# First mixer of a four-layer model on one core: convolution sums moved from GpSimd to VectorE, with silus, rotary and scaled values at other levels

## What was changed

The three sums of a convolution are done by VectorE, each as one multiply-and-add that reads a shifted view of the padded tile, the tap's weight and the running sum, and writes the sum back (`conv`). ScalarE writes only the first tap. The spare tiles go, with the waits on them. GpSimd keeps the masks and the two copies of the diagonal.

In VectorE's queue the multiply-and-adds of the next head are spread over levels 2 to 5 by the table `CONVS_AT` (pairs of tensor, 0 for q, 1 for k, 2 for v, and tap). The rotary of k goes from level 3 to level 4, and the scaled values "vb", with the product and the memset beside them, from level 4 to level 3. ScalarE's silus of k, q and v go to levels 4, 5 and 6, and the load of the Ln and Exp tables from level 5 to level 6. PE's instructions are the same, in the same order.

```diff
--- before.py
+++ after.py
@@ -254,7 +254,6 @@
     k.pj = take("pj", [P, KEYS])
     k.mg, k.mrot, k.k_sq = [take(n, [P, T]) for n in ("g", "rot", "k_sq")]
     k.q_sq = k.sq2[:, 1, :]
-    k.taps = [take("tap", [P, T])[:], k.pj[:, 0:T], k.pj[:, T:2 * T]]
     k.dec, k.decb, k.expg = [take(n, [P, T]) for n in ("dec", "decb", "expg")]
     k.invT = take("invT", [P, T])
     k.decd, k.um, k.xs, k.inv, k.invTd = [take(n, [P, TC * HALF]) for n in ("decd", "um", "xs", "inv", "invTd")]
@@ -340,6 +339,7 @@
 
 
 CONV_ORDER = (1, 0, 2)
+CONVS_AT = {2: ((1, 0), (1, 1)), 3: ((1, 2), (0, 0), (0, 1)), 4: ((0, 2), (2, 0)), 5: ((2, 1), (2, 2))}
 
 
 def head_shares(hd):
@@ -1069,12 +1069,7 @@
         act.wait_ge(*dve_done.at("fill", UNIT["mix", hd, CONV_ORDER.index(j)]))
         if hd >= 2:
             act.wait_ge(*dve_done.at("o", hd - 2))
-        if (hd, j) != (0, CONV_ORDER[0]):
-            act.wait_ge(*k.pool_done.at("conv", *((hd, 1) if j == 0 else (hd, 0) if j == 2 else (hd - 1, 2))))
-        act.activation(dst[:], k.mpad[j][:, 3:], ACT.Copy, scale=vcol("gdn_conv", w0 + 3)).then_inc(*mark())
-        for s in range(3):
-            act.activation(k.taps[s], k.mpad[j][:, s:s + T], ACT.Copy,
-                           scale=vcol("gdn_conv", w0 + s)).then_inc(*mark("taps", hd, j))
+        act.activation(dst[:], k.mpad[j][:, 3:], ACT.Copy, scale=vcol("gdn_conv", w0 + 3)).then_inc(*mark("tap", hd, j))
 
     act.wait_ge(*unit_done.at(UNIT["mix", 0, 1]))
     w_split()
@@ -1109,7 +1104,7 @@
     def silu(hd, which):
         j, x = {"q": (0, k.mq), "k": (1, k.mk), "v": (2, k.mv)}[which]
         x = x[hd % 2][:]
-        act.wait_ge(*k.pool_done.at("conv", hd, j))
+        act.wait_ge(*dve_done.at("mix_conv", hd, j, 2))
         act.activation(x, x, ACT.Silu).then_inc(*mark("silu", hd, which))
         if which != "v":
             act.wait_ge(*now())
@@ -1152,12 +1147,9 @@
             fill.part(share[3])
             if following and lev < 4:
                 taps(hd + 1, CONV_ORDER[lev - 1])
-            if following and lev == 4:
-                silu(hd + 1, "k")
-                silu(hd + 1, "q")
-            if following and lev == 5:
-                silu(hd + 1, "v")
-            if lev == 5:
+            if following and lev >= 4:
+                silu(hd + 1, "kqv"[lev - 4])
+            if lev == LEVELS - 1:
                 ln_exp_tables()
             if following and lev == LEVELS - 1:
                 norm_root(hd + 1, "k")
@@ -1563,7 +1555,7 @@
             return
         u, hd, n = UNIT[name], name[1], name[2]
         if hd > 0 and n < 3:
-            dve.wait_ge(*act_done.at("taps", hd - 1, CONV_ORDER[n]))
+            dve.wait_ge(*dve_done.at("mix_conv", hd - 1, CONV_ORDER[n], 2))
         if hd > 0 and n == 3:
             dve.wait_ge(*act_done.at("gate", hd - 1))
         if hd > 0 and n == 4:
@@ -1574,6 +1566,13 @@
         scaled(k.mix_lands[n], bank[BANK[name]][:], "fill", u)
         w_low()
 
+    def conv(hd, j, s):
+        dst, w0 = (k.mq, k.mk, k.mv)[j][hd % 2], hd * 4 + j * 16
+        dve.wait_ge(*act_done.at("tap", hd, j))
+        dve.wait_ge(*now())
+        dve.scalar_tensor_tensor(dst[:], k.mpad[j][:, s:s + T], vcol("gdn_conv", w0 + s), dst[:], ALU.mult,
+                                 ALU.add).then_inc(*mark("mix_conv", hd, j, s))
+
     dve.wait_ge(*unit_done.at(UNIT["ba",]))
     scaled(k.mrot[:], bank[BANK["ba",]][:], "ba")
     for n in range(2):
@@ -1582,6 +1581,9 @@
         scaled(k.mix_lands[n], bank[BANK["mix", 0, n]][:], "fill", u)
     w_low()
     first = Fill([("mix", 0, n) for n in range(2, 8)], fill_piece)
+    for j in (1, 0):
+        for s in range(3):
+            conv(0, j, s)
     first.part(4)
     dve.wait_ge(*act_done.at("beta"))
     for c in range(TC):
@@ -1593,6 +1595,8 @@
     for c in range(TC):
         dve.scalar_tensor_tensor(k.col["g"][:, :, c], k.t8[2][:, c, :], -1.0, k.neg_a[:], ALU.mult,
                                  ALU.mult).then_inc(*mark("g"))
+    for s in range(3):
+        conv(0, 2, s)
     first.part(8)
     gl_ps = bank[7][:, 0:HEADS * TC].rearrange("p (h c) -> p h c", h=HEADS)
     gc_ps = bank[6][:, 0:HEADS * TC].rearrange("p (h c) -> p h c", h=HEADS)
@@ -1700,18 +1704,19 @@
             for j in {5: (0, 1), 6: (2, 3)}.get(lev, ()):
                 dve.wait_ge(*pe_done.at("score", hd, j))
                 dve.wait_ge(k.decay_loaded, 16 * (hd + 1))
-                if following and j == 0:
-                    dve.wait_ge(*k.pool_done.at("conv", hd + 1, 2))
                 dve.tensor_tensor(k.pj[:, KEY_AT[j]:KEY_AT[j] + T - j * P], ret_scores(k, j), k.decay[:, 0:T - j * P],
                                   ALU.mult).then_inc(*mark("pj", hd, j))
-            if lev in (2, 3):
-                rope((q_r, k_r)[lev - 2], rot, hd)
-            if lev == 4:
+            if lev in (2, 4):
+                rope((q_r, k_r)[lev // 2 - 1], rot, hd)
+            if lev == 3:
                 dve.wait_ge(*pe_done.at("v_t", hd))
                 dve.tensor_tensor(mq[:], mq[:], k.expg[:], ALU.mult).then_inc(*mark())
                 dve.wait_ge(*now())
                 scaled_tiles(k.expg, bank[3][:], "beta", hd, "vb", hd)
                 dve.memset(k.state[:], 0.0).then_inc(*mark("state", hd, 0))
+            if following:
+                for j, s in CONVS_AT.get(lev, ()):
+                    conv(hd + 1, j, s)
             fill.part(share[4] + (share[3] if later else 0))
         for c in range(TC):
             dve.wait_ge(*act_done.at("us", hd))
@@ -2157,13 +2162,6 @@
 def pool_program(k):
     pool, pe_done, dve_done, mark, now = k.nc.gpsimd, k.pe_done, k.dve_done, k.pool_done.mark, k.pool_done.now
 
-    def conv(hd, j, sums=range(3)):
-        dst = (k.mq, k.mk, k.mv)[j][hd % 2]
-        pool.wait_ge(*k.act_done.at("taps", hd, j))
-        for s in sums:
-            pool.wait_ge(*now())
-            pool.tensor_tensor(dst[:], dst[:], k.taps[s], ALU.add).then_inc(*mark("conv", hd, j))
-
     def mask(hd, lev):
         pool.wait_ge(*(pe_done.at("xs", hd, lev - 1) if lev > 1 else pe_done.at("um_t", hd)))
         if lev == 1:
@@ -2179,8 +2177,6 @@
             pool.wait_ge(*now())
             pool.tensor_copy(diagonal(k.invT, b), by_block(k.invTd)[half_rows(b)]).then_inc(*mark("diagonal", hd))
 
-    for j in CONV_ORDER:
-        conv(0, j)
     for hd in range(HEADS):
         mask(hd, 1)
         for lev in range(2, LEVELS):
@@ -2188,10 +2184,6 @@
                 mask(hd, lev)
             else:
                 diagonals(hd)
-            if hd + 1 < HEADS and lev < 4:
-                conv(hd + 1, CONV_ORDER[lev - 2])
-            elif hd + 1 < HEADS and lev < 6:
-                conv(hd + 1, CONV_ORDER[2], range(2) if lev == 4 else range(2, 3))
     stage = ("ffn", 0)
     for m in range(1, KT):
         pool.wait_ge(*k.act_done.at("h_sq", stage, m))
```

## The computation

```
q_r, k_r, v_r, g_r, q_d, k_d, v_d, g_d, b_d, a_d = split(hn @ w_in)
q_r, k_r = rotary(q_r), rotary(k_r)                       # retention heads
y_r = rms(retention_chunkwise(q_r, k_r, v_r)) * silu(g_r)
qkv = silu(causal_dwconv(concat(q_d, k_d, v_d), conv_w))  # 4 taps per channel
q_d, k_d = l2norm(q_d), l2norm(k_d)                       # gated-delta heads
beta = sigmoid(b_d);  g = -exp(a_log) * softplus(a_d + dt_bias)
y_d = rms_norm(gated_delta_chunkwise(q_d, k_d, v_d, g, beta), out_gain) * silu(g_d)
mixer = concat(y_r, y_d) @ w_out
```

## The kernel as it stood

| what | before |
|---|---|
| median of the runs | 2648.3 us |
| the profiled execution's own time | 2649.12 us |
| its span, first to last instruction | 2647.3 us |
| PE busy | 2618.3 us (99% of the span) |
| VectorE busy | 1516.4 us (57%) |
| ScalarE busy | 1144.2 us (43%) |
| GpSimd busy | 160.8 us (6%) |
| granted TensorE clock | 1.000 |

### Its profile

The page is one execution under the profiler, slowest core; times in us unless marked ns, Lnnn a source line. Parts: engine busy times, 40 slices in busy tenths (PEclk is TensorE's granted clock), DMA queues, the critical chain, the costliest instruction groups (busy, mean ns, idle before and its releaser), DMA issues.

```text
span 2647.3 us, 32120 instructions
## 1 busy us (share of the span) xinstructions
PE 2618.3 (99%) x13010; PEld 2101.0 (79%) x13010; DVE 1516.4 (57%) x2105; ACT 1144.2 (43%) x1697; POOL 160.8 (6%) x147
## 2 busy tenths in 40 slices
PE   8999999999999999999999999999999999999998
PEld 6777778888887888887777888888877778888887
DVE  4666667565778656567765554434456754534433
ACT  6444354343566433335565333322346652423322
POOL 2222010000010000000111000000001100000000
PEclk9999999999999999999999999999999999999999
DMA  4211113323322333323111322222221122223332
GB/s 158 74 61 61 60 64 104 97 95 103 111 89 96 108 97 100 98 96 104 60 61 56 103 96 93 99 96 96 96 80 56 56 80 96 96 96 99 100 96 72
DMA packets 66674, 235.38 MB, mean 89 GB/s; under 512 B 7520, under 2 KB 8160, under 8 KB 66528
## 3 DMA queue, kind: packets, MB, share of 16 engines
q1 hardware_dynamic: 63504, 228.35, 26.5%
q10 hardware_dynamic: 3024, 4.99, 0.6%
HBM read 231.21 MB, written 2.10 MB: 88 GB/s over the span
## 4 chain that ended last, share of the span: by engine, by line
PE 89%; DVE 6%; ACT 3%; issue 1%; POOL 0%; DMA 0%; SPq 0%; ACTq 0%; DVEq 0%
PE bank L473 27%; PE bank L475 27%; PE bank L474 27%; DVE w_lo_k L1510 1%; PE bank L827 1%; PE bank L848 1%; ACT w_hi_k L997 1%; PE bank L897 1%; PE bank L837 1%; DVE xr_lru L1829 0%; PE bank L915 0%; DVE kept_att L1948 0%; PE bank L905 0%; PE bank L688 0%; DVE rot_att L1976 0%
## 5 line engine op out<-in xcount | busy, mean ns | idle before, releaser
L473 PE MATMUL bank<-x_hi_k,w_hi_k 128*128 128x512 f32 x2152 | 865.9, 402 | 9.9 <-DVE x_lo_k L1517 9.0
L997 ACT ACTIVATE w_hi_k<-raw_k 128x1024 fp32r<-128x1024 f32 x431 | 454.8, 1059 | 894.2 <-PE bank L475 892.6
L475 PE MATMUL bank<-x_hi_k,w_lo_k 128*128 128x512 f32 x2152 | 841.1, 391 | 0.0
L474 PE MATMUL bank<-x_lo_k,w_hi_k 128*128 128x512 f32 x2152 | 839.7, 390 | 0.0
L1510 DVE TENSOR_TENSOR w_lo_k<-raw_k,w_hi_k 128x1024 fp32r<-128x1024 f32 x431 | 534.3, 1240 | 166.8 <-ACT w_hi_k L997 166.7
L473 PEld LDWEIGHTS bank<-x_hi_k,w_hi_k 128*128 128x128 f32 x2152 | 405.0, 188 | 106.9 <-issue 14.7
L475 PEld LDWEIGHTS bank<-x_hi_k,w_lo_k 128*128 128x128 f32 x2152 | 404.6, 188 | 86.5
L474 PEld LDWEIGHTS bank<-x_lo_k,w_hi_k 128*128 128x128 f32 x2152 | 405.4, 188 | 82.1 <-issue 4.1
L473 PE MATMUL bank<-y_hi_k,w_hi_k 128*128 128x512 f32 x1136 | 445.1, 392 | 4.2 <-DVE y_lo_k L1864 3.3
L475 PE MATMUL bank<-y_hi_k,w_lo_k 128*128 128x512 f32 x1136 | 442.2, 389 | 0.0
L474 PE MATMUL bank<-y_lo_k,w_hi_k 128*128 128x512 f32 x1136 | 442.1, 389 | 0.0
(11 more groups left out here) (328 smaller groups left out, 2273.1 us busy)
## 6 DMA issues: line engine op xcount, KB each, us to landing
raw_k<-wstream SPq DMA_DIRECT2D x431, 512.0 KB, 3.4
outT<-h_k ACTq DMA_DIRECT2D x8, 256.0 KB, 2.8
h_k<-xT SPq DMA_DIRECT2D x4, 256.0 KB, 8.8
h_k<-xT ACTq DMA_DIRECT2D x4, 256.0 KB, 8.1
decay_mix<-constants ACTq DMA_DIRECT2D x4, 256.0 KB, 2.7
vec_k<-vectors SPq DMA_DIRECT2D x1, 282.5 KB, 10.1
cos_mix<-constants SPq DMA_DIRECT2D x1, 256.0 KB, 9.7
sin_mix<-constants SPq DMA_DIRECT2D x1, 256.0 KB, 9.9
```

The source lines that it names most:

```text
L473: pe.matmul(dst, wh, rh, start=start, stop=False)
L474: pe.matmul(dst, wh, rl, start=False, stop=False)
L475: return pe.matmul(dst, wl, rh, start=False, stop=stop)
L997: act.activation(k.w_hi[:, u % SPLIT, :], k.raw[:, u % RAW, :], ACT.Copy).then_inc(*hi_done.mark())
```

## Forecast, written ahead of the run

PE, busy 2618.3 of 2647.3 us, was taken as the bound; 3 x (2.4 + 0.3 - 1.14) = 4.7 plus 1.6 us in head 3 gave 6.3 us slower, 2654.6 us. Own range 2651.3 to 2656.2; 8 in 10, 2650.5 to 2658.0.

## On the chip

New time over old: 1.0033, so close to no change.

The changed kernel takes **2657.06 us** (median of six runs, 2656.34 to 2657.54), the kernel before 2648.10 us (six runs, 2647.82 to 2648.89): 9.0 us more, a ratio of 1.0033 with a 95% interval of 1.0023 to 1.0044. The profiled execution took 2657.12 us, its span 2655.7 us.

What follows compares the result with a forecast made beforehand.

Steps and rivals of the forecast that it cites:

- What goes: Heads 0 to 2: PE's two waits for masks and one inside the score products vanish, giving back 1.14 us a head.
- The rotary of k: Level 5's first score waits for the rotary behind level 4's updates: 2.4 us in heads 0 to 2, 1.6 in head 3.
- The steps through VectorE: VectorE's queue followed through head 1: level 4's updates start at 181.8, rotary ends at 185.4, score goes at 185.5.
- The bound of 1.6 us: Low bound of PE's stand at the score in heads 0 to 2, if VectorE catches up altogether.
- The table load: ScalarE's load at level 6, with silu of v, delays PE 0.3 us in heads 0 to 2; bounds 0 and 0.43.
- What costs nothing: VectorE's 27 us of multiply-and-adds are covered, dropped ScalarE copies return nothing, PE's waits of some 2 us leave its clock up.
- The sum: Whole kernel: 4.7 us over heads 0 to 2 plus 1.6 in head 3, together 6.3 us slower, 2654.6 us.
- The first: Rival: masks decide and the rotary of k is hidden, so only returned waits count: -2.5 us, 2645.8; 10%.
- The second: Rival: two of nine multiply-and-adds a head meet a mask, take 1.70 us; score 5.7 us later over the heads, 2660.3; 8%.

Runs made afterwards that it cites:

- Experiment 6: Changed kernel with the rotary of k back at level 3, scaled values at level 4, multiply-and-adds spread over levels 1, 2, 4 and 5: 2644.45 us.
- experiment 5: Changed kernel with level 3's three multiply-and-adds moved to level 4, behind the rotary of k: 2651.42 us.
- experiment 4: Changed kernel with two more, unused 128x512 products on PE straight ahead of level 5's first score: 2654.31 us.
- experiment 3: Changed kernel with level 5's two score products behind that level's fill on PE instead of ahead of it: 2644.93 us.
- experiment 2: Kernel before with only the rotary of k moved to level 4 and scaled values to level 3, sums still on GpSimd: 2659.18 us.
- experiment 1: Changed kernel with the rotary of k back at level 3 and scaled values at level 4, sums left on VectorE as changed: 2650.59 us.

## Looking back

### Why the prediction was right, and the term that it missed

The forecast, slower by 6.3 us to 2654.6, has the direction and the mechanism. The measured 9.0 us lie above the forecast's own range (2651.3 to 2656.2) and inside the one for 8 in 10 (2650.5 to 2658.0).

- **What goes.** Right. The mask waits are gone, and the four instructions of level 5's two score products take 1.77 us in head 1 for 2.14 before. Experiment 6 measures the 1.14 us a head nearly by themselves: 1.03 us a head come back, together with the table load in its new place.
- **The rotary of k.** Right in size. Forecast 2.4 us a head, measured 2.45; in head 3, 1.6 and 1.54. (The forecast had `inv` ready in time for level 5's `xs`; it came 0.1 us late, and `xs` starts 2.27 us after the `inv` products for the 2.15 of the earlier trace rows, too little to show in the wait list.) The steps through VectorE hold up too: the operation beside a mask took 1.23 us, 0.54 more than 0.69, for the 0.6 that were taken. Head 1 started 1.83 us later than before; with that, level 4's update was forecast for 183.63 and came at 183.83, the score for 187.33 and came at 187.52. The bound of 1.6 us, if VectorE is not late, is what experiment 5 measured: 1.54.
- **The table load.** 0.17 us a head (line 680's product starts 0.40 us after the fill product before it, for 0.23 before), where 0.3 was taken. In ScalarE's timeline the next activation starts where the load ends, 201.44 + 1.28 = 202.72:

```profile
201.44 1.28 ACT L1001 ACT_TABLE_LOAD   x1
202.74 0.69 ACT L1008 ACTIVATE k_sq_mix<-bank,eps_col_k 128x512 f32<-128x512 f32 x1
```

  The Trainium skill, "ScalarE: Activation LUTs", section "What ACT_TABLE_LOAD costs", adds a drain of about 1.38 us; as the earlier trace rows did, this load shows none.
- **What costs nothing.** Half of it failed. The multiply-and-adds are covered in the opening, which even became 0.37 us shorter: PE is busy for all 36.00 us from 30 to 66, where it was for 35.86 in the earlier trace rows. The step that failed is the sentence "A wait of PE of some 2 us has not lowered its clock", by which the clock was counted at 0. In the profiled execution it cost 1.61 + 1.72 = 3.33 us, and experiment 4 took 2.75 us off the median by filling the wait alone (0.14 of the difference is its longer head 3; the rest isn't settled). The one row that the sentence rested on was a single outcome of a thing that has two. The wait in it is this one of the kernel before, with the clock at 1.00 behind it:

```profile
833.58 0.50 PE L473 MATMUL bank<-y_hi_k,w_hi_k 128*128 128x512 f32 x1 [1.85 <-DVE y_lo_k L1864]
```

  In experiment 3 the same product waits for the same 1.85 us, and there the clock falls behind it (the product, and the window that follows), as it does in experiment 4 from 839.6 to 843.0 us:

```profile
829.62 0.50 PE L473 MATMUL bank<-y_hi_k,w_hi_k 128*128 128x512 f32 x1 [1.85 <-DVE y_lo_k L1872]
```

```profile
831.00:834.40 3.40, 3.37 (x9) 2.17 (x8) 3.31 (x5) 2.10 (x3) 0.00 (x0) 0.50 0.38 142
```

  In the other six profiles it does not. The same place shows that the price of a fall hangs on what follows. A second wait of 1.4 us stands behind this one where the clock stays up (before, the product behind it starts at 837.99, 4.41 us after the first). Where the clock falls, PE's slower work fills that wait: the same product starts 4.41 us after the first in experiment 3 and 4.45 in experiment 4, so these falls cost 0.16 us at most. In the heads no wait follows, and a fall costs its full 1.6 to 1.7.

- **The sum.** Heads 0 to 2 without the clock: 3 x 1.57 = 4.7 us, as forecast, though small misses offset each other in it (a table load 0.13 under, the late `xs` 0.1 over); head 3 1.61 for 1.6; the clock 3.3 for 0; the opening -0.4 for 0. That makes 9.2, against 9.0 in the medians.
- **The rivals.** The first, that the rotary is hidden, is refuted by the wait list. The second, that VectorE's queue runs over by 5.7 us, gave 2660.3, 3.2 us above what was measured. Its reason is refuted: all 36 multiply-and-adds took 0.74 to 0.75 us. That the forecast's time was exceeded all the same was the clock, and not this.

What stays open: in which of three equal waits the clock falls. In the profiled execution, and in that of experiment 2, it was heads 0 and 2 and not head 1. The mean clock of the six timed runs (0.999 in the run of 2656.34 us, 0.998 in four of 2656.71 to 2657.40, 0.997 in that of 2657.54) goes with their times, as if a fall more or less made the difference, but this is not shown: those runs have no record of where the clock fell, and a mean to three decimals cannot count falls (two profiled executions without any between the opening and the end give 1.000, in experiment 1, and 0.999, in experiment 6).

### What to carry to other kernels

In an engine that works through its queue in order, an operation is as late as the last wait ahead of it: before moving one to "a later level with more room", add up what stands between that level's release and the engine that needs the result. Where the two don't fit, give the waiting engine other work ahead of its wait (as in experiment 3), or leave the operation early and put the new work where its engine is idle (as in experiment 6). A stand of the matmul engine (time in which it waits) is priced with its clock: where a wait as long as those behind which the clock fell here (1.85 to 2.6 us) comes new into a stretch of dense work, put the loss of a fall, here 1.7 us, into the range, also where one row shows a wait of that length that passed without it. If another wait follows close behind, the fall can be hidden in it. Work moved off an engine that releases others pays only if the engine that takes it has the slack at that very level; with the rotary in its old place, the same nine sums a head lost 1.0 us a head in one spread (experiment 1) and gave 1.0 back in another (experiment 6).

### What was not expected of the hardware

- The clock fell behind waits of 2.45 us (two of three) and of 2.6 us (two of three, experiment 2), and behind the one of 1.85 us in two executions (experiments 3 and 4) and not in the other six. Behind the waits of 1.46 us (three) and 1.54 us (one in the change, one in experiment 2, four in experiment 5) it did not fall in the executions profiled. Each fall lasted 3.4 us at 1.2 GHz. The Trainium skill, "TensorE: Matmul & The Clock Gate", section "Why this matters for your kernels", warns only of idle gaps longer than these; here the measurement decides.
- A rotary operation of 64 x 512 on VectorE, beside one GpSimd multiply of 128 x 256 that took 0.74 us, took 1.23 us for 0.69. The multiply-and-adds that followed one another started 0.85 us apart for a duration of 0.75.
